# Experts 1 to 14 of a two-group MoE layer: the prompt's w1 and w3 products as seven block products of 64-row halves

**Trace summary.** The page is one execution under the profiler, slowest core; times in us unless marked ns, Lnnn a source line. Parts: engine busy times, 40 slices in busy tenths (PEclk is TensorE's granted clock), DMA queues, the critical chain, the costliest instruction groups (busy, mean ns, idle before and its releaser), DMA issues.

```text
span 2579.1 us, 33176 instructions
## 1 busy us (share of the span) xinstructions
PE 2518.2 (98%) x13428; PEld 1782.3 (69%) x13428; DVE 1032.5 (40%) x1895; ACT 455.6 (18%) x848; POOL 378.6 (15%) x478
## 2 busy tenths in 40 slices
PE   7999999999999999999999999989999999999997
PEld 3555666677777777777775444667888878888785
DVE  2566777422354544455456467851000000000005
ACT  2334776200111100011102112120000000000003
POOL 2334443000000000000050012021111111111113
PEclk9999999999999999999999999999999999999999
DMA  7004112210111101101011072449777787777875
GB/s 273 25 16 122 39 50 85 64 33 25 33 42 32 41 17 42 49 25 41 25 41 53 17 278 90 163 178 347 270 246 259 240 278 267 248 258 240 278 268 204
DMA packets 228991, 342.08 MB, mean 133 GB/s; under 512 B 7312, under 2 KB 108976, under 8 KB 228896
## 3 DMA queue, kind: packets, MB, share of 16 engines
q1 hardware_dynamic: 220704, 318.27, 36.1%
q0 software_dynamic: 8192, 22.49, 3.4%
HBM read 312.66 MB, written 28.08 MB: 132 GB/s over the span
## 4 chain that ended last, share of the span: by engine, by line
PE 92%; ACT 2%; POOL 2%; DVE 1%; DMA 1%; issue 1%; SPq 1%; DVEq 0%; POOLq 0%; ACTq 0%
PE PS L2180 35%; PE PS L2403 21%; PE PS L2421 9%; PE PS L2084 6%; PE PS L2279 5%; PE PS L2175 4%; PE PS L2410 2%; POOL RT L740 2%; PE PS L2126 2%; ACT RT L971 2%; PE PS L2053 1%; DMA R<-in_w_in_dram 1%; PE PS L2349 1%; PE PS L2136 1%; PE PS L2385 1%
## 5 line engine op out<-in xcount | busy, mean ns | idle before, releaser
L2403 PE MATMUL PS<-RQ,R 128*128 128x160 f32 (+1 forms) x3072 | 423.9, 298 | 0.0
L2403 PEld LDWEIGHTS PS<-RQ,R 128*128 128x128 f32 x3072 | 416.6, 190 | 0.4 <-issue 0.4
L2180 PE MATMUL PS<-R,RW 128*128 128x320 f32 x928 | 255.9, 432 | 0.0
L2180 PE MATMUL PS<-RQ,RT 128*128 128x320 f32 x912 | 250.2, 432 | 0.0
L1828 DVE TENSOR_TENSOR RQ<-RQ,PS 128x160 f32<-128x160 f32 (+1 forms) x128 | 40.8, 319 | 481.3 <-ACT RQ L1160 481.3
L2180 PEld LDWEIGHTS PS<-R,RW 128*128 128x128 f32 x928 | 175.9, 190 | 72.8 <-issue 0.2
L2421 PE MATMUL PS<-R,RQ 128*128 128x512 f32 x512 | 224.4, 596 | 0.5 <-DVE RQ L1828 0.5
L2180 PEld LDWEIGHTS PS<-RQ,RT 128*128 128x128 f32 x912 | 172.9, 190 | 71.6 <-issue 0.2
L724 POOL TENSOR_TENSOR carried<-half 128x1 f32<-128x1 f32 x154 | 52.1, 338 | 893.3 <-DVE RQ L1834 492.3
L2421 PEld LDWEIGHTS PS<-R,RQ 128*128 128x128 f32 x512 | 95.8, 190 | 121.0 <-issue 121.0
L2084 PE MATMUL PS<-R,RW 128*128 128x512 f32 (+1 forms) x480 | 176.4, 525 | 2.3 <-DMA R<-in_w_in_dram 2.3
(11 more groups left out here) (358 smaller groups left out, 3021.0 us busy)
## 6 DMA issues: line engine op xcount, KB each, us to landing
R<-in_e_w_dram SPq DMA_DIRECT2D x80, 2048.0 KB, 10.8
RV<-in_e_w_dram SPq DMA_DIRECT2D x16, 2048.0 KB, 7.9
RW<-in_w_in_dram SPq DMA_DIRECT2D x39, 512.0 KB, 4.1
R<-in_w_ada_dram SPq DMA_DIRECT2D x16, 1024.0 KB, 5.1
RT<-in_p_all_dram SPq DMA_DIRECT2D x30, 256.0 KB, 3.2
RT<-in_w_in_dram SPq DMA_DIRECT2D x13, 512.0 KB, 5.3
RY<-in_x_dram SPq DMA_DIRECT2D x10, 512.0 KB, 3.8
y_rows<-RW SPq DMA_DIRECT2D x10, 512.0 KB, 2.8
```

The source lines that it names most:

```text
L2180: last = pe.matmul(dst[:, h, :], a[:, k, :], b[:, k, HN * h:HN * h + HN], start=k == 0, stop=k == depth - 1)
L2403: last = pe.matmul(ab_ps[j % 2][:, m, 0:n], w_half[c][:, k, (j % 4) * P:(j % 4 + 1) * P], xgT[:, k, 0:n], start=k == 0, stop=k == KD - 1)
```

**Starting point.**

| | before |
|---|---|
| median of 3 runs | 2584.0 us (2583.89 to 2584.11) |
| span of the profiled execution | 2579.1 us |
| TensorE matmul busy | 2518.2 us (98%) |
| VectorE busy | 1032.5 us (40%) |
| ScalarE busy | 455.6 us (18%) |
| chain that ended last | 92% TensorE |
| HBM traffic over the span | 132 GB/s, with slices of 240 to 278 GB/s among the experts |

**Reference program.**

```python
def _expert_choice(h, r_w, r_b, w1, w3, w2):
    ...
    gate, idx = lax.top_k(aff.T, cap)
    xg = hf[idx]
    a = jnp.einsum('ecd,edf->ecf', xg, w1)
    b = jnp.einsum('ecd,edf->ecf', xg, w3)
    out = jnp.einsum('ecf,efd->ecd', jax.nn.silu(a) * b, w2) * gate[..., None].astype(h.dtype)
    y = jnp.zeros_like(hf).at[idx.reshape(-1)].add(out.reshape(-1, D))
    return y.reshape(B, T, D)
```

**Patch.** For experts 1 to 14 the prompt rows and w1 (and w3) are each cut in four: rows in two halves of 64, the contraction and the columns in halves of 512. Seven products of blocks (M1 to M7) with sums and differences of blocks take the place of eight. VectorE forms the sums of the weights (T1 to T4, each 128 partitions by 2,048 elements, for w1 and w3) and of the rows (S1 to S4), T3 and T4 in place over the weights. In a product, 64 row columns are stationary and 256 weight columns move, twice side by side, so the gated result has rows on partitions; ScalarE and VectorE combine the partial results, and TensorE turns the gated blocks before w2. The sample rows get their own w1 and w3 products (64 matmuls in four column groups) at the head of each expert, after a wait for all four halves. The loads of w1 and w3 for experts 2 to 15 become quarters (1 MB), each after the product that spends its place. Expert 15 keeps the plain form; w2 is unchanged.

```diff
+
+        HR, QN = CAP_P // 2, 256
+        quarter_of_w = lambda a: a.rearrange("p (k n) -> p k n", k=KH)
+        w_t1 = [quarter_of_w(RT[:, 0:2048]), quarter_of_w(RT[:, 4096:6144])]
+        w_t2 = [quarter_of_w(RT[:, 2048:4096]), quarter_of_w(RW[:, 0:2048])]
+        x_s = [RY[:, 3072 + 256 * i:3328 + 256 * i].rearrange("p (k n) -> p k n", k=KH) for i in range(4)]
+        a11b, a22b, a21b, a12b, b11b, b22b, b21b = (RC[:, QN * i:QN * i + QN] for i in range(7))
+        X_PS, Y_PS = [PS[:, 3, 0:QN], PS[:, 5, 0:QN]], [PS[:, 4, 0:QN], PS[:, 6, 0:QN]]
+        g_turn_ps = [PS[:, bank, 0:QN].rearrange("p (i h n) -> p i h n", i=2, h=2) for bank in (0, 1, 4, 6)]
+        abl_ps = PS[:, 2, :].rearrange("p (m n) -> p m n", m=2)
+        gsl_ps = PS[:, 2, 0:QW].rearrange("p (c q n) -> p c q n", c=2, q=4)
+
...
+
+
+
+        PRODUCTS = ("w1 M1", "w3 M1", "w1 M2", "w3 M2", "w1 M6", "w3 M6", "w1 M7", "w3 M7", "turn G11", "w1 M5", "w3 M5", "w1 M4", "w3 M4",
+                    "w1 M3", "turn G22", "w3 M3", "turn G21", "turn G12")
+        KEPT = ("w1 M1", "w3 M1", "silu C11", "w1 U", "w3 U", "w1 M7", "w3 M7", "copy G11", "silu C22", "copy G22", "silu C21", "silu C12",
+                "copy G21", "copy G12")
+        SUMS = ("w1 T1", "w3 T1", "x S1", "x S2", "x S3", "x S4", "w1 T2", "w3 T2", "w1 T3", "w3 T3", "w1 C11", "w3 C11", "w1 T4", "w3 T4", "G11",
+                "w1 C22", "w3 C22", "G22", "w1 C21", "w3 C21", "G21", "G12")
...
-            sp.wait_ge(sample_ab_done, 1)
+            sp.wait_ge(sample_products_and_turns, 1)
             for part in range(4):
                 load_half(1, part)
...
+            def load_quarters(e, parts, kh):
+                for part in parts:
+                    w, lo = HALVES[part]
+                    sp.dma_start(w_half[part][:, KH * kh:KH * kh + KH, :], w[ds(e, 1), 512 * kh:512 * kh + 512, lo:lo + 512]
             with sp.Fori(2, NE) as e:
-                for part, (done, n) in enumerate(((ab_done, 4), (ab_done, 4), (ab_done, 8), (ab_done, 8), (w2_product_done, 2), (w2_product_done, 3))):
-                    sp.wait_ge(done, (8 * e - 8 if done is ab_done else 3 * e - 3) + n)
+
+                def after(product_name, parts, kh):
+                    sp.wait_ge(product_done, product(e - 1, product_name))
+                    load_quarters(e, parts, kh)
+
+                sp.wait_ge(sum_ready, summation(e - 1, "w3 T1"))
+                after("w3 M1", (0, 1), 0)
+                after("w3 M7", (2, 3), 0)
+                after("w3 M4", (0, 1), 1)
+                after("w3 M3", (2, 3), 1)
+                for part in (4, 5):
+                    sp.wait_ge(w2_product_done, 3 * e - 5 + part)
                     load_half(e, part)
...
-            def expert(e, more):
-                for j in range(KD):
-                    silu_of(e, j, CAP)
-                if more:
-                    act.wait_ge(xg_p_turned, e + 2)
-                    act.activation(xgT[:, :, 0:CAP_P], xt_p, ACT.Copy).then_inc(xgT_p_copied, 1)
+            def keep(e, after, dst, src):
+                act.wait_ge(product_done, product(e, after))
+                act.activation(dst, src, ACT.Copy).then_inc(partial_kept, 1)
+
+            def g_silu(e, block, at):
+                act.wait_ge(sum_ready, summation(e, "w1 " + block))
+                act.activation(at, at, ACT.Silu).then_inc(partial_kept, 1)
+
+            def copy_g(e, block):
+
+                n, first_k, first_row = {"G11": (0, 0, 0), "G22": (1, KH, HR), "G21": (2, 0, HR), "G12": (3, KH, 0)}[block]
+                act.wait_ge(product_done, product(e, "turn " + block))
+                act.activation(gT[:, first_k:first_k + KH, first_row:first_row + HR].rearrange("p (h i) n -> p i h n", h=2),
+                               g_turn_ps[n], ACT.Copy).then_inc(partial_kept, 1)
+
+            def expert(e):
+                act.wait_ge(sample_products_and_turns, 2 * e + 1)
+                act.activation(silu_s, abl_ps[:, 0, :], ACT.Silu).then_inc(sample_silu_done, 1)
+                keep(e, "w1 M1", a11b, X_PS[0])
+                keep(e, "w3 M1", b11b, X_PS[1])
+                g_silu(e, "C11", a11b)
+                keep(e, "w1 M6", a21b, X_PS[0])
+                keep(e, "w3 M6", b21b, X_PS[1])
+                keep(e, "w1 M7", a22b, Y_PS[0])
+                keep(e, "w3 M7", b22b, Y_PS[1])
+                copy_g(e, "G11")
+                g_silu(e, "C22", a22b)
+                copy_g(e, "G22")
+                g_silu(e, "C21", a21b)
+                act.wait_ge(product_done, product(e, "w1 M3"))
+                act.activation(a12b, X_PS[0], ACT.Silu).then_inc(partial_kept, 1)
+                copy_g(e, "G21")
+                copy_g(e, "G12")
+                act.wait_ge(xg_p_turned, e + 2)
+                act.activation(xgT[:, :, 0:CAP_P], xt_p, ACT.Copy).then_inc(xgT_p_copied, 1)
 
             route("x1", PT)
             act.wait_ge(xg_p_turned, 1)
...
-            def expert(e, more, between=None):
-                for j in range(KD):
-                    gated_silu(e, j, CAP)
-                if more:
-                    xs_copied(e + 1)
+            def difference(dst, a, b):
+                dve.tensor_tensor(dst, a, b, ALU.subtract).then_inc(sum_ready, 1)
+
+            def row_sums(e, rows, at, dst):
+
+                a11, a12, a21, a22 = (at[:, k:k + KH, r:r + HR] for r in (0, HR) for k in (0, KH))
+                s1, s2, s3, s4 = dst
+                dve.tensor_tensor(s1, a21, a22, ALU.add).then_inc(sum_ready, 1)
+                dve.wait_ge(sum_ready, summation(e, rows + " S1"))
+                difference(s2, s1, a11)
+                difference(s3, a11, a21)
+                dve.wait_ge(sum_ready, summation(e, rows + " S2"))
+                difference(s4, a12, s2)
+
+            def block_sum(e, after, partial, at, ps):
+
+                dve.wait_ge(product_done, product(e, after))
+                dve.wait_ge(partial_kept, kept(e, partial))
+                dve.tensor_tensor(at, at, ps, ALU.add).then_inc(sum_ready, 1)
+
+            def g_product(e, block, at, b):
+                dve.wait_ge(partial_kept, kept(e, "silu " + block))
+                if block != "C12":
+                    dve.wait_ge(sum_ready, summation(e, "w3 " + block))
+                dve.tensor_tensor(at, at, b, ALU.mult).then_inc(sum_ready, 1)
+
+            def expert(e):
+
+                shallow, deep, left, right = slice(0, KH), slice(KH, KD), slice(0, QN), slice(QN, 2 * QN)
+                for c in range(4):
+                    dve.wait_ge(expert_half_in[c], 32 * e)
+                for m in range(2):
+                    difference(w_t1[m], w_half[2 + m][:, shallow, :], w_half[m][:, shallow, :])
+                dve.wait_ge(xgT_p_copied, e + 1)
+                row_sums(e, "x", xgT, x_s)
+                for m in range(2):
+                    difference(w_t2[m], w_half[2 + m][:, deep, :], w_t1[m])
+                dve.wait_ge(sample_silu_done, e + 1)
+                dve.tensor_tensor(silu_s, silu_s, abl_ps[:, 1, :], ALU.mult).then_inc(sample_gated_and_copied, 1)
+                dve.wait_ge(sample_products_and_turns, 2 * e + 1)
+                for m in range(2):
+                    difference(w_half[2 + m][:, shallow, :], w_half[2 + m][:, deep, :], w_half[2 + m][:, shallow, :])
+                block_sum(e, "w1 M2", "w1 M1", a11b, Y_PS[0])
+                dve.wait_ge(sample_products_and_turns, 2 * e + 2)
+                dve.tensor_copy(gT[:, :, CAP_P:CAP].rearrange("p (q c) n -> p c q n", c=2), gsl_ps).then_inc(sample_gated_and_copied, 1)
+                block_sum(e, "w3 M2", "w3 M1", b11b, Y_PS[1])
+                dve.wait_ge(sum_ready, summation(e, "w3 T2"))
+                for m in range(2):
+                    difference(w_half[m][:, deep, :], w_half[m][:, deep, :], w_t2[m])
+                g_product(e, "C11", a11b, b11b)
+                block_sum(e, "w1 M5", "w1 M7", a22b, X_PS[0])
+                block_sum(e, "w3 M5", "w3 M7", b22b, X_PS[1])
+                g_product(e, "C22", a22b, b22b)
+                block_sum(e, "w1 M4", "w1 U", a21b, Y_PS[0])
+                block_sum(e, "w3 M4", "w3 U", b21b, Y_PS[1])
+                g_product(e, "C21", a21b, b21b)
+                dve.wait_ge(product_done, product(e, "w3 M3"))
+                g_product(e, "C12", a12b, X_PS[1])
+                xs_copied(e + 1)
                 sample_out(e, 3 * e + 1)
-                prompt_out(e, 3 * e + 2, between)
+                prompt_out(e, 3 * e + 2)
 
 
             for piece in range(4):
...
-            def expert(e, more):
+            def sample_gated(dst):
+                for m in range(2):
+                    for k in range(KD):
+                        for q in range(4):
+                            last = pe.matmul(dst[32 * q:32 * q + 32, m, :], xgT[:, k, CAP_P:CAP], w_half[2 * (q // 2) + m][:, k, QW * (q % 2):QW * (q % 2) + QW],
+                                             start=k == 0, stop=k == KD - 1)
```

(165 more changed lines are left out.)

**Estimate beforehand.** TensorE set the time before; VectorE was forecast to join the path before G11. Expert 1's wait and the slower experts gave 2584 + 13 + 6 = 2603 us; the forecast was 2602 us, range 2588 to 2617 us.

**Effect.** New time over old: 1.0019, so close to no change.

The changed kernel takes 2588.8 us (2585.52 to 2591.77, 19 runs) where the kernel before takes 2584.0 us (2581.77 to 2585.57, 19 runs): a ratio of 1.0019, 95% interval 1.0012 to 1.0026, about 5 us slower. The two profiled executions have spans of 2589.9 and 2579.1 us. Read from there on, the traces fit the medians.

What follows compares the result with a forecast made beforehand.

Steps and rivals of the forecast that it cites:

- two losses that add up: Expert 1's wait for four halves, 13 us once, and about 0.4 us more an expert, 6 us in fourteen.
- TensorE has less to do, by 1.9 us an expert: Expert loop on TensorE: 34.8 us of w1 and w3 go, 32.9 us of products and turns come.
- VectorE then sets the pace: Expert loop: G11 ready at about 23.6 us, TensorE wants it at 21.4; about 54.2 us an expert, 0.4 more.
- The allowance of 0.4 us for waits: VectorE before G11: waits between steps totalling 22.2 us, started about 1 us in, bring G11 to about 23.6 us.
- The forecast's margin of 2.2 us: Expert loop: G11 comes from VectorE at about 23.6 us, while TensorE wants it at 21.4 us.
- expert 1 waits once, for 13 us: Expert 1's start: four halves, not two, 8.4 MB at about 310 GB/s, land near 1770.5 us; 13 us once.
- the strongest way to the other side: VectorE's sums hidden, 1.9 us kept in fourteen experts, expert 1 loses only 13 us: 2571 us; faster given 0.10.

**Why the prediction had the sign right and the size wrong.**

The main cause of the slower time is one wait at expert 1: the changed kernel wants all four halves of expert 1's w1 and w3 (8.4 MB, issued only when expert 0's sample products are done) before its first matmul. TensorE idles 17.0 us there, and the stretch from expert 0's last w2 product to expert 1's first grows from 49.7 to 67.1 us, by 17.4. The block products gain 1.03 us in each of the 13 steps behind it, 13.4 us, and the step to expert 15, which keeps the plain form, loses 1.2 us: +5.2 us in the traces, 4.8 us between the medians. With expert 1 alone put back to the plain form the kernel took 2570.6 us, and with expert 1 still in block form but only an eighth of its two right halves loaded 2570.7 us, both 18 us under the changed kernel's 2588.8 us.

The sign came out as forecast, but not by the forecast's path. The forecast had two losses that add up, one at expert 1 and one in every expert. In the runs the experts behind it gained, and with the 13 us forecast for expert 1 the sum would have been 13 - 13.4 + 1.2 = 0.8 us, nearly level. That the kernel still came out slower, and that 2588.8 us lies just inside the low end of the forecast's 2588 to 2617 us, is in part luck: one loss was undersized where the other was not there.

**That TensorE has less to do, by 1.9 us an expert: right in kind, mis-sized.** Before, w1 and w3 took 34.8 us. The forecast put the new products, with the turns (transposes) of the gated blocks, at 32.9 us. They take 33.8 us: 35.2 us from the first sample product to the w2 sample product, less 1.5 us for turning the next expert's rows. A sample set took 7.05 us as forecast; a block product takes 1.79 us in the mean, waits included, where 1.76 us was forecast, and each of the five pairs of turns holds TensorE for 0.27 to 0.37 us where 0.24 was forecast. The gain that reached the end was 1.03 us an expert.

**That VectorE then sets the pace, 0.4 us an expert slower than before: this step failed, and it is the largest miss.** The forecast took 6 us for it over the loop where the loop gained 13.4, which is 19.4 us of the sum. It had G11, the first gated block that TensorE turns, ready 23.6 us into the expert, and TensorE there at 21.4. In the trace TensorE starts that turn 2172.06 - 2150.29 = 21.8 us into the expert, after a wait of 0.17 us. Over the whole expert loop these waits add up to 1.9 us, in twelve experts (TensorE's waits in the changed kernel: us in total, times, longest):

```profile
PE PS L2589 <- DVE RC L1965: 1.9, 12, 0.2
```

VectorE's line up to G11 in the changed kernel (start us, length us):

```profile
2151.14 2.29 DVE L1942 TENSOR_TENSOR RT<-R,RV 128x2048 f32<-128x2048 f32 x1
2153.35 2.28 DVE L1942 TENSOR_TENSOR RT<-R 128x2048 f32<-128x2048 f32 x1
2155.56 0.42 DVE L1948 TENSOR_TENSOR RY<-RQ 128x256 f32<-128x256 f32 x1
...
2166.19 0.41 DVE L1959 TENSOR_TENSOR RC<-RC,PS 128x256 f32<-128x256 f32 x1
2166.52 0.41 DVE L1985 COPY RQ<-PS 128x256 f32<-128x256 f32 x1
2166.86 0.41 DVE L1959 TENSOR_TENSOR RC<-RC,PS 128x256 f32<-128x256 f32 x1
2167.18 2.28 DVE L1942 TENSOR_TENSOR RV<-RV,RT 128x2048 f32<-128x2048 f32 x1
2169.38 2.28 DVE L1942 TENSOR_TENSOR R<-R,RW 128x2048 f32<-128x2048 f32 x1
2171.59 0.42 DVE L1965 TENSOR_TENSOR RC<-RC 128x256 f32<-128x256 f32 x1
```

The lengths were forecast well, 2.28 us and 0.42 us. But an instruction mostly starts 0.07 to 0.09 us before the one ahead of it ends: the steps are 2.20 us and 0.33 us. From the start of the first weight sum to the end of G11 the seventeen instructions take 20.9 us, where the forecast had 22.2 us: about 1.2 us of it by these overlaps and 0.15 by lengths. The allowance of 0.4 us for waits was not needed, and the first sum started 0.85 us into the expert in place of 1. So G11 was ready at 21.7 us, 1.9 us sooner than forecast, and TensorE was there at 21.6. The forecast's margin of 2.2 us was within what a sum of lengths and a round allowance can be off by. With half of every weight sum left out the steady expert fell only from 52.75 to 52.52 us, and the kernel from 2588.8 to 2586.4 us: VectorE was 0.2 us an expert on the path, not 2.2.

The Trainium skill, "VectorE: DVE Perf Modes", section "The TRN2 errata — SBUF-src ops pay a fixed extra latency per instruction", gives a float32 `tensor_tensor` as (N + 151) cycles at 0.96 GHz, 2291 ns for 2,048 elements. The trace agrees for the length (2.28 to 2.29 us), while the start-to-start step here is 2.20 us.

**That expert 1 waits once, for 13 us: right, and undersized.** The forecast took the four halves to arrive at 310 GB/s, a rate for which it showed no row. By its own times, 1770.5 less 1756.8 us, that makes 13.7 us, not 13. The last half was to land 27 us after the first issue and landed 29.3 us after it (1749.2 to 1778.5 us), 8.4 MB at 286 GB/s. GpSimd's row gathers and adding of results shared the DMA engines meanwhile, with 1.3 of the 10.3 MB moved between 1749 and 1779 us. So expert 1's first matmul came 16.2 us later than before. And the forecast left out the clock: after the 17.0 us idle it stood at 0.50, and thirteen pairs of matmuls took 0.43 us in place of 0.215. With matmuls of the identity matrix, which nobody reads, filling the gap to its end the clock stayed at 1.00 and expert 1 took 38.6 us from its first matmul to w2 in place of 41.3, or 2.7 us less; before the change it took 40.0 us. The Trainium skill, "TensorE: Matmul & The Clock Gate", section "What's actually happening", has the slow clock as the default and activity as what releases it; the trace agrees (0.50 after the idle, 0.99 after 5.4 us of matmuls).

**That the strongest way to the other side was sums short enough to be hidden, with all of the 1.9 us kept and 2571 us in the end:** this came half true. The sums were all but hidden, the loop kept 1.03 us of the 1.9, and expert 1 lost 17.4 us and not 13.

**Not foreseen:** 1.0 us of idle of TensorE at the head of expert 15, the first instruction behind the loop. Its cause stays open; the profile shows no releaser, and none of the five edited kernels removed it.

So the forecast sum was 13 + 6 = 19 us, and the measured one 17.4 - 13.4 + 1.2 = 5.2 us. The misses, 4.4 us more at expert 1 and 1.2 at expert 15 against 19.4 less in the loop, partly cancel.

**What to carry to other kernels.**

When a loop body changes, price its first pass apart from the steady one. Here the loop body wants four weight halves at its start, where the one before wanted two. That cost nothing in thirteen passes, where TensorE never waited for a load, and 17.4 us in the one pass whose loads could only just be issued. With a plain first pass the kernel kept the gain, at 2570.6 us and 0.9945 of the time of the kernel before.

When a second engine comes close to the bottleneck, add up the steps between starts, read from back-to-back rows, and not the lengths of its instructions. Here fifteen overlaps of about 0.08 us were more than half of the margin by which VectorE seemed to set the pace, and a round start and a round allowance for waits made up most of the rest.

**What the runs showed of the hardware.**

- A rest much shorter than the 17.0 us lowered the clock too. With an eighth of the right halves loaded TensorE was idle 2.2 us ahead of expert 1, behind 1.7 us of turns, and the clock fell to 0.50 for 2.8 us of matmuls. With 3.1 us idle behind 15 us of identity matmuls six pairs were slow. With 0.76 us idle it stayed at 1.00.
- GpSimd's tiny operations stretch beside VectorE's sums. The profile's groups of GpSimd in the expert stretch (busy us, mean ns, idle before), before and then after:

```profile
L724 POOL TENSOR_TENSOR carried<-half 128x1 f32<-128x1 f32 x99 | 33.2, 335 | 579.8 <-DVE RQ L1834 442.3 <-DVE RQ L1844 134.3
```

```profile
L777 POOL TENSOR_TENSOR carried<-half 128x1 f32<-128x1 f32 x101 | 122.1, 1209 | 368.5 <-DVE RQ L1921 219.5 <-DVE RQ L1931 145.7
```

  The same one-column operation takes 1209 ns in the mean in place of 335. With half of every weight sum left out of the changed kernel it takes 521 ns over the same stretch, so the stretching goes with VectorE's sums. The Trainium skill, "GPSIMD Engine Reference", section "Specifications", says that its SBUF interfaces are shared with VectorE, with contention where a VectorE instruction has two SBUF inputs, as these sums have. It cost nothing that shows here: none of TensorE's waits in the changed kernel's expert loop is for GpSimd or for the gathered rows.
